# Tile order, load order and PSUM pairs in the prologue of a two-layer encoder kernel

## The edit

x comes in four loads of two tiles instead of eight of one, each with a semaphore of its own; unit 0 is loaded between the first two and the last two. The tiles go in turn into three PSUM pairs (PC, PD, PB). Unit 0 is split after x's first four tiles. Memory's first product stands before the last tile's transposes and the other three behind them. Unit 1 is split right behind the last tile, with memory's four copies between its chunks; the router's weights, the spill, the copy of x and the stores of zeros follow it. PE no longer waits for the router's loads.

```diff
@@ -377,6 +377,9 @@
         def nat_tile(i):
             return NT + i if i < MT else i - MT
 
+        def nat_bank(i):
+            return [PC, PD, PB][i % 3]
+
         def w_width(u):
             return {2: BW, 3: BW + H}.get(u, HALF)
 
@@ -460,12 +463,12 @@
             sp.dma_start(CO[:, :], consts).then_inc(c_ld, 16)
             sp.dma_start(OT[:, 0:MT * D].rearrange("p (t d) -> p t d", t=MT), mem[0].rearrange("(t p) d -> p t d", p=P)
                          ).then_inc(nat_ld[0], 16)
-            load_unit(first, 0, 0)
-            for t in range(NT):
-                i = t + 1
-                if i >= NAT:
-                    sp.wait_ge(nat_ld[i % NAT], 16)
-                sp.dma_start(RC[:, t * D:(t + 1) * D], x[0, t * P:(t + 1) * P, :]).then_inc(nat_ld[i % NAT], 16)
+            for i in range(1, NAT):
+                if i == 3:
+                    load_unit(first, 0, 0)
+                sp.dma_start(RC[:, (2 * i - 2) * D:2 * i * D].rearrange("p (t d) -> p t d", t=2),
+                             x[0, (2 * i - 2) * P:2 * i * P, :].rearrange("(t p) d -> p t d", p=P)
+                             ).then_inc(nat_ld[i], 16)
             load_unit(first, 0, 1)
             sp.dma_start(hmask[:, :], chunk_mask).then_inc(misc_ld, 16)
             sp.dma_start(wr[:, :, :], w_router.rearrange("(k p) e -> p k e", p=P)).then_inc(misc_ld, 16)
@@ -659,25 +662,26 @@
 
             first = lambda s, n: n
             for i in range(MT + NT):
-                if i == MT:
+                if i == MT + NT // 2:
                     high_parts(first, 0)
                 act.wait_ge(nat_tr, i + 1)
-                nc.scalar.activation(in_part(0, nat_tile(i)), flat([PC, PD][i % 2]).rearrange("p (k q) -> p k q", k=8),
+                nc.scalar.activation(in_part(0, nat_tile(i)), flat(nat_bank(i)).rearrange("p (k q) -> p k q", k=8),
                                      ACT.Copy, scale=SX).then_inc(nat_a, 1)
-                if i >= MT and i % 2 == 1:
-                    copy_kv(first, i // 2 - 1)
+            for k in range(0, KD, 2):
+                high_parts(first, 1, range(k, k + 2))
+                if k >= 2:
+                    copy_kv(first, k // 2 - 1)
+            copy_kv(first, 3)
             act.wait_ge(misc_ld, 48)
             nc.scalar.activation(WRS[:, 0, :, :], wr[:, :, :], ACT.Copy, scale=SW).then_inc(wr_hi, 1)
             act.wait_ge(nat_v, NT + MT)
             act.dma_start(mem_t, RA[:, 0:KD * N_MEM].bitcast(F16)).then_inc(mt_st, 16)
 
             act.wait_ge(par_ld, 96)
-            act.wait_ge(w_ld[1], 64)
             act.dma_start(out[0], x[0]).then_inc(x0_ld, 16)
             act.wait_ge(zero_ok, 1)
             act.dma_start(x1_rows[T:T + P, :], zeros).then_inc(zero_st, 16)
             act.dma_start(y_sum[T:T + P, :], zeros).then_inc(zero_st, 16)
-            high_parts(first, 1)
             with act.Fori(0, LAYERS) as l:
                 at = lambda s, n: l * per[s.name] + n
 
@@ -1051,15 +1055,15 @@
 
             first = lambda s, n: n
             for i in range(MT + NT):
-                if i == MT:
+                if i == MT + NT // 2:
                     low_parts(first, 0)
                 v.wait_ge(nat_a, i + 1)
-                low_part(in_part(1, nat_tile(i)), flat([PC, PD][i % 2]).rearrange("p (k q) -> p k q", k=8), SX,
+                low_part(in_part(1, nat_tile(i)), flat(nat_bank(i)).rearrange("p (k q) -> p k q", k=8), SX,
                          in_part(0, nat_tile(i))).then_inc(nat_v, 1)
+            low_parts(first, 1)
             v.wait_ge(misc_ld, 48)
             v.wait_ge(wr_hi, 1)
             low_part(WRS[:, 1, :, :], wr[:, :, :], SW, WRS[:, 0, :, :]).then_inc(wr_lo, 1)
-            low_parts(first, 1)
 
             with v.Fori(0, LAYERS) as l:
                 at = lambda s, n: l * per[s.name] + n
@@ -1653,19 +1657,18 @@
 
             first = lambda s, n: n
             for i in range(MT + NT):
-                n = max(i - MT + 1, 0)
-                if i != 1:
-                    pe.wait_ge(nat_ld[n % NAT], 16 * (n // NAT + 1))
-                if i >= 2:
-                    pe.wait_ge(nat_a, i - 1)
-                    pe.wait_ge(nat_v, i - 1)
-                if i >= MT and i % 2 == 0:
-                    memory_kv(first, i // 2 - 1)
+                if i % 2 == 0:
+                    pe.wait_ge(nat_ld[i // 2], 16)
+                if i >= 3:
+                    pe.wait_ge(nat_v, i - 2)
+                if i == MT + NT - 1:
+                    memory_kv(first, 0)
                 src = OT[:, i * D:(i + 1) * D] if i < MT else RC[:, (i - MT) * D:(i - MT + 1) * D]
-                transposes([PC, PD][i % 2], src, 8).then_inc(nat_tr, 1)
+                transposes(nat_bank(i), src, 8).then_inc(nat_tr, 1)
+            for j in range(1, 4):
+                memory_kv(first, j)
             pe.wait_ge(nat_a, NT + MT)
             pe.wait_ge(nat_v, NT + MT)
-            pe.wait_ge(misc_ld, 48)
             with pe.Fori(0, LAYERS) as l:
                 at = lambda s, n: l * per[s.name] + n
```

## The program it belongs to

```python
for l in range(DEPTH):                    # DEPTH 2, x is (1, 1024, 1024), mem is (1, 256, 1024)
    proj = x @ w_in[l] + b_in[l]
    (fq, fk, fv, ff, rq, rk, rv, rg, hf, hi, hq, hg, mq, gate) = jnp.split(proj, SPLIT_POINTS, axis=-1)
    ...
    mk, mv = jnp.split(mem @ w_mem_kv[l], 2, axis=-1)
    o_mem = memory_attention(_heads(mq), _heads(mk), _heads(mv))
    ...
    x = _layer_norm(DEEPNORM_ALPHA * x + mixed, ln_g[l, 0], ln_b[l, 0])
    x = _layer_norm(DEEPNORM_ALPHA * x + grouped_moe(x, w_router, b_router, w_e_in[l], w_e_out[l]), ...)
```

## The kernel as it stood

| | before |
|---|---|
| median of 3 executions | 3029.14 us (3028.87 to 3040.99) |
| profiled execution, its own time | 3028.08 us |
| its span in the profile | 3026.4 us |
| PE busy | 2771.5 us, 92% of the span |
| DVE busy | 1536.7 us, 51% |
| ACT busy | 1176.2 us, 39% |
| mean DMA rate over the span | 131 GB/s |

### Its profile

One profiled execution on the slowest core, in us unless ns is written; L12 is line 12 of the kernel. 1 busy time (PEld: TensorE's weight loads), 2 busy tenths in 40 slices (PEclk: granted clock), 3 DMA queues, 4 the chain that ended last, 5 costly groups with the idle time before them and its releaser, 6 DMA issues.

```text
span 3026.4 us, 47343 instructions
## 1 busy us (share of the span) xinstructions
PE 2771.5 (92%) x15812; PEld 1447.8 (48%) x15813; DVE 1536.7 (51%) x2439; ACT 1176.2 (39%) x1886; POOL 265.8 (9%) x224
## 2 busy tenths in 40 slices
PE   5999999999999689999869999999999995999993
PEld 3545554554444335454435555545544443444541
DVE  3243474344345677656543344633443466478664
ACT  3234413222232256646542444132222321477664
POOL 0000000000000014222200000000000000133320
PEclk8999999999999889999969999999999997999997
DMA  7200001111114379987832000111111153699975
GB/s 259 70 2 29 29 18 36 53 36 53 53 50 176 144 264 326 330 280 228 260 114 70 25 5 29 36 36 35 53 36 53 63 202 119 231 332 368 346 262 146
DMA packets 150761, 397.55 MB, mean 131 GB/s; under 512 B 13684, under 2 KB 58912, under 8 KB 149888
## 3 DMA queue, kind: packets, MB, share of 16 engines
q1 hardware_dynamic: 132960, 326.54, 29.8%
q0 software_dynamic: 14816, 54.12, 7.1%
q10 hardware_dynamic: 2816, 14.68, 1.3%
HBM read 342.86 MB, written 56.63 MB: 132 GB/s over the span
## 4 chain that ended last, share of the span: by engine, by line
PE 78%; DVE 6%; issue 5%; ACT 3%; PEld 3%; DMA 2%; DVEq 1%; ACTq 0%; PEldq 0%; SPq 0%; POOL 0%; POOLq 0%
PE PA L2067 15%; PE PA L1622 10%; PE PA L1623 10%; PE PA L1624 10%; PE PB L2086 7%; PE PC L1616 4%; PE PB L1624 3%; PE PB L1623 3%; PE PB L1622 3%; PE PD L1622 2%; PE PD L1624 1%; PE PD L1623 1%; DVE WK L1119 1%; PE PA L1740 1%; PEld PA L1622 1%
## 5 line engine op out<-in xcount | busy, mean ns | idle before, releaser
L2067 PE MATMUL PA<-XT,RA 128*128 128x512 f16 x2304 | 510.2, 382 | 9.7 <-DVE RA L1042 6.3
L1622 PE MATMUL PA<-XT,W 128*128 128x512 f16 x1216 | 463.0, 381 | 10.2 <-DVE W L1042 9.5
L1623 PE MATMUL PA<-XT,W 128*128 128x512 f16 x1216 | 462.8, 381 | 0.0
L1624 PE MATMUL PA<-XT,W 128*128 128x512 f16 x1216 | 462.3, 380 | 0.0
L2067 PEld LDWEIGHTS PA<-XT,RA 128*128 128x128 f16 x2304 | 226.0, 98 | 276.3 <-issue 14.6
L1042 DVE SCALAR_TENSOR_TENSOR XT<-OT,XT 128x1024 f16<-128x1024 f32 x256 | 294.9, 1219 | 39.9 <-ACT XT L900 39.9
L824 ACT ACTIVATE WK<-PA,bT 128x512 f32<-128x512 f32 x128 | 87.9, 687 | 494.9 <-PE PA L1624 494.4
L1042 DVE SCALAR_TENSOR_TENSOR W<-W 128x512 f16<-128x512 f32 (+2 forms) x320 | 199.9, 661 | 145.8 <-ACT W L653 134.2
L2086 PE MATMUL PB<-W,WK 128*128 128x512 f16 x1152 | 259.3, 382 | 6.7 <-DVE W L1042 4.4
L900 ACT ACTIVATE XT<-OT 128x1024 f16<-128x1024 f32 x240 | 230.8, 1043 | 45.1 <-issue 42.2
L1275 DVE SCALAR_TENSOR_TENSOR MKV<-WK,PB 128x512 f32<-128x512 f32 x96 | 66.0, 688 | 338.5 <-PE PB L1624 338.5
(11 more groups left out here) (361 smaller groups left out, 4146.0 us busy)
## 6 DMA issues: line engine op xcount, KB each, us to landing
OT<-in_w_e_in_dram SPq DMA_DIRECT2D x256, 512.0 KB
RA<-in_w_e_out_dram SPq DMA_DIRECT2D x128, 512.0 KB
W<-in_w_in_dram SPq DMA_DIRECT2D x104, 512.0 KB, 4.7
W<-in_w_branch_dram SPq DMA_DIRECT2D x32, 256.0 KB, 4.9
W<-in_w_out_dram SPq DMA_DIRECT2D x16, 512.0 KB, 5.2
x_rows<-RC SPq DMA_DIRECT2D x16, 512.0 KB, 5.2
y_sum<-RC SPq DMA_DIRECT2D x16, 512.0 KB, 5.8
OT<-y_sum SPq DMA_DIRECT2D x16, 512.0 KB, 4.2
```

Of the source, the lines that this page charges most:

```text
L1622: mm(dst, lhs(0), rhs(0), start=first, stop=False)
L1623: mm(dst, lhs(0), rhs(1), start=False, stop=False)
L1624: return mm(dst, lhs(1), rhs(0), start=False, stop=last)
L2067: q = mm(PA[:, half, :], ROWS[:, a, k * P:(k + 1) * P], EIS[:, b, k, half * HALF:(half + 1) * HALF], start=k == 0 and a + b == 0, stop=k = ...
```

## Measured

About level: a run takes 0.41% less time than it did.

| | before | after |
|---|---|---|
| median | 3034.95 us (9 executions, 3028.31 to 3041.42) | 3022.01 us (9 executions, 3017.11 to 3029.20) |
| profiled execution, its own time | 3028.08 us | 3018.64 us |
| its span | 3026.4 us | 3016.9 us |
| unit 1's first product starts at | 57.61 us | 44.04 us |

The ratio is 0.9959, 95% interval 0.9947 to 0.9971: 12.4 us faster, between 9 and 16.

What follows compares the result with a forecast made beforehand. The prediction took a chain before the first long product, then almost unbroken PE work, as the bound. An earlier start (13.5 us) and faster first matmuls (1.7 us) sum to 15 us, giving 3013.5 us, range 3010.5 to 3018.5.

Steps and rivals of the forecast that it cites:

- the start as summed: Ahead of the first long product: unit 1 starts near 44 instead of 57.6 us, 15 us gained with faster first matmuls.
- 13.5 us from the chain: Chain of x tiles, weight splits and memory products before unit 1: its start moves from 57.6 to near 44 us.
- 1.7 us from matmuls that no longer begin at half clock: Unit 1's first eight matmuls, 0.43 us apart before, should take 0.216 us each: 1.7 us more gained.
- The transposes of x0 to x3: Start of TensorE's work: eight transposes take 1.74 us at the slow clock; x3 through PE near 19.5 us.
- memory's weights: Split on DVE after x3: 8 x 0.68 = 5.5 us, ending near 27.1 us.
- x7 left DVE: Last x tile, behind the first memory product of about 3.5 us: through DVE near 35.5 us.
- The transfers of unit 1's weights: Loads ahead of unit 1's split: they take the DMA engines to about 33 us, ahead of that split.
- what is gained at this start should reach the end unchanged: From unit 1 on, PE is busy almost without a break, so the start's 15 us should remain at the end.
- the 3029.14 us from which the gain was taken off: Starting time of the whole old kernel: the median of the three executions that stood ahead of the prediction.
- The range: Whole kernel time: 3010.5 to 3018.5 us around 3013.5 us; faster by over 0.5% had chance 0.54.
- The feared slow case: Clock stays at 1.2 GHz for memory products and some 30 us of unit 1: about 3038 us; slower by over 0.5%, 0.04.

Runs made afterwards that it cites:

- the kernel after once more: The changed kernel run again with nothing changed, for a second profile and set of executions: 3023.03 us (8 executions), ratio to before 0.9971.

## Looking back

### Why the prediction was half right: the start as summed, the end not

The main cause of the measured outcome is that the first long product starts 13.57 us earlier (44.04 instead of 57.61 us) and at the full clock, 15.24 us ahead after 20 matmuls. At the end the kernel is 12.4 us faster (ratio 0.9959, 0.9947 to 0.9971); the 3 us between are about the size of the time that it additionally loses to a lower granted clock behind the start (4.2 us, standard error 1.6).

**The start came out as summed, in part by luck.** The sum had unit 1 start near 44 us, with 13.5 us from the chain and 1.7 us from matmuls that no longer begin at half clock. Measured: 44.04, 13.57 and 1.67 us. Two errors inside it cancelled. The transposes of x0 to x3 ran at the full clock from 13.9 us on, not at the slow one (1.09 us for eight, 1.74 expected), so memory's weights were split by 25.4 and not by 27.1 us. But x6 and x7 landed only at about 26.5 us, which the sum had not looked at, and x7 left DVE at 35.2 us (35.5 expected). The transfers of unit 1's weights, put at about 33 us and ahead of the split, ended at 34.87 us; ACT waited 0.93 us for them and DVE 0.33 us. The same transfers would have held the split if x7 had come earlier.

**What each part of the change brings.** With the split alone moved ahead of the router, spill, copy and stores the start was 3.1 us earlier; with the new loads, tile order and third PSUM pair but the split left behind them, 7.3 us; both together 13.6 us. In the profile with the split alone moved the last x tile came 0.9 us later than before, so that part is nearer to 4.0 us (an estimate from these rows). Neither alone lets the split run beside memory's products and hand PE over without a wait, and in both single cases the clock had fallen at the start of the projection.

**The steps that failed: "what is gained at this start should reach the end unchanged", and the 3029.14 us from which the gain was taken off.** PE is busy 92% of the span, but its clock is not constant, and it differs between executions. In two profiles of the new kernel the lead of 15.24 us over the first profile of the old one had become 9.98 and 2.9 us at the last matmul; against a second, slower profile of the old one 17.6 us had become 20.95 and 13.8. The mean of the four pairs is 16.4 us after 20 matmuls and 11.9 us at the end. In the profile that ends 2.9 us ahead the largest loss lies at 143 us, in the work that broadcasts running sums (four-row matmuls of 0.53 us, after waits of 1.9 us at 129 us and 0.7 us at 141 us): there the clock fell to half for 3.4 us in one profile and 20.5 us in the other, and the lead shrank by 1.5 and 9.3 us. In the two profiles of the kernel before, the same work ran at the full clock. With unused matmuls placed in that stretch the drop was absent in the one profile taken, and the kernel took 3020.26 us. The Trainium skill, page "TensorE: Matmul & The Clock Gate", section "A second HAM failure mode: psum-queue depth-cycling", tells of a kernel in which short idle times between groups of matmuls make the clock swing between its two levels. This case agrees only in part: the fall at 143 us comes behind such waits, but waits of 1.9 and 0.8 us stood ahead of the same work in the old kernel, which kept the full clock.

Over many executions the accounts are: work (span times granted clock) 2905.1 us before and 2892.4 us after, 12.7 us less, and the time lost to the lower clock equal within errors (127.7 ± 1.3 and 128.2 ± 2.0 us). Yet the prologue alone should have made that loss 3.4 us smaller, since it holds 17.1 us at half clock before and 10.2 us after in the first profiles. So about 3.9 us of loss, with a standard error of 2.4, were added elsewhere. With all executions on record (59 of the old kernel, 17 of the new) it is 4.2 us with a standard error of 1.6, and 7.6 us if the old kernel's prologue is taken from its second profile (23.9 us at half clock). That is of the size of the difference between 15.2 and 12.4 us.

**The range.** It was hung on 3029.14 us, the median of three executions. Nine executions have 3034.95, and 29 others 3034.96. Of the 8.5 us between the 3013.5 us named and the 3022.01 measured, 5.8 us are this low starting point and 2.7 us the smaller gain, so the larger part of the miss is the small sample, and the mechanism the smaller part. 3029.14 less the measured 12.4 us would have been 3016.7, inside 3010.5 to 3018.5. The range was sized for errors in the sum and left out that an unchanged kernel spreads over 16 us (3026.2 to 3042.6), much of it with the clock: span and lost time (span times one less the granted clock) have a correlation of 0.89 over 29 executions of the old kernel and 0.97 over the first nine of the new one. The feared slow case, a clock that stays at half through unit 1, did not come: from 44 to 142 us TensorE had the full clock. It had been put at 3038 us, but its own terms (13.5 us gained, 15 and 11 us lost) add up to 3040 us or a little more.

**What stays open.** That the unbroken start makes the drop at 143 us likelier is not shown, though the loss behind the start is larger in the mean in the kernels that have it. Three profiles of kernels that start so, with the sums' work unchanged, had it (3.4, 20.5 and, with 15 transposes added, 20.5 us); of four that start after a wait, one had it (10.2 us, the split alone moved) and three had none. That sparse work is what lets it happen rests on one profile with that work filled, and sparse work alone is not enough: the second layer runs the same instructions near 1650 us, and there all eight profiles had the full clock. What decides in which execution the clock falls stays open.

### What to carry to other kernels

Find the chain ahead of the first long product and count what the reorder takes from it; where two parts each shorten one of two chains that end together, both made can bring more than the sum of each alone (here 3.1 and 7.3 us alone, 13.6 together). A gain at the front of a kernel bound by TensorE reaches the end less what the clock takes: count the half-clock stretches of both traces before calling a lead final, and take a second profile of each, since one pair here gave 2.9 us and another 20.95 for the same change. Compare kernels also by span times granted clock, whose standard deviation between executions here was 2.3 and 3.5 us (after, before), that of the spans 4.1 and 4.9. A median of three executions is no anchor for a range of 8 us.

### What the runs showed of the hardware

TensorE's clock differs between executions of one kernel. The same kernel showed, in the same work at 143 us, 3.4 us and 20.5 us at 1.2 GHz instead of 2.4. Four-row matmuls of 512 float32 columns took 2.0 to 2.1 us for four at the full clock and 3.8 us at the half; the second in the timeline of the kernel after once more:

```profile
145.09 3.78 PE L1715 MATMUL PC<-WK,CO 4*128 4x512 f32 x4
```

In the kernel after, TensorE had done nothing but transposes since 8.85 us, without a break longer than 0.4 us, when eight of them went from 1.94 to 1.09 us at 13.9 us; so transposes alone raised the clock. It fell again at 20 us, during a wait of 4.6 us. The Trainium skill, page "TensorE: Matmul & The Clock Gate", section "Part 1: The HAM clock gate (the "warmup" mystery)", says that one kernel differs from run to run in how many matmuls it runs cold; here the unchanged kernel before had 10.24 us at half clock around its first long product in one profile and 13.65 us in the other.
